# A one-word tile moved from in front of the fp32r weight tiles to behind them

## The edit

`eps_t`, the bias of a few square roots, is declared behind the six weight tiles instead of ahead of them. So the weight tiles begin at a multiple of 64 bytes, and each lies lower by what `eps_t` took. No instruction is added, taken away or put in another place.

```diff
             sb("below_weights", [P, STAGE_WORDS], F32, part)
-            eps_t = sb("eps_t", [P, 1], F32, part)
             w_hi = [sb(f"w_hi{s}", [P, KD, P], F32R, part) for s in range(3)]
             w_lo = [sb(f"w_lo{s}", [P, KD, P], F32R, part) for s in range(3)]
+            eps_t = sb("eps_t", [P, 1], F32, part)
```

## The computation

```python
def trunk(x, ...):
    for i in range(DEPTH):                      # DEPTH = 2
        xn = rmsnorm(x, g_mix[i])
        if i % N_MIXERS == 0:
            y, (C, n, m) = mlstm_mixer(xn, ...)     # xn @ w_in, chunked mLSTM, @ w_out
        else:
            y, v = chunk_mlp_mixer(xn, ...)         # gelu(xn @ w_in), mixing over 128 tokens, @ w_out
        x = x + y
        x = x + swiglu(rmsnorm(x, g_ffn[i]), f_w_gu[i], f_w_down[i])
    return rmsnorm(x, g_final)

def swiglu(xn, w_gu, w_down):                   # D_MODEL = 1024, D_FF = 2816
    g, up = jnp.split(xn @ w_gu, 2, axis=-1)
    return (jax.nn.silu(g) * up) @ w_down
```

## Where the time went without the edit

| | before |
|---|---|
| median of 3 runs | 2758.46 us |
| the profiled execution, its own time | 2762.86 us |
| its span in the trace | 2761.1 us |
| mean granted TensorE clock | 0.996 |
| PE busy | 2731.9 us (99%) |
| DVE, POOL, ACT busy | 1503.8, 1120.4, 736.7 us |

### Its profile

How to read it: one execution, slowest core, us unless ns; L and a number is a source line. 1 busy time by engine, 2 the same in 40 slices (tenths; PEclk the granted TensorE clock), 3 DMA queues, 4 the chain that set the end, 5 groups by cost and what they waited for, 6 DMA issues and landing times.

```text
span 2761.1 us, 48525 instructions
## 1 busy us (share of the span) xinstructions
PE 2731.9 (99%) x18554; PEld 2700.0 (98%) x18554; DVE 1503.8 (54%) x2864; ACT 736.7 (27%) x1482; POOL 1120.4 (41%) x731
## 2 busy tenths in 40 slices
PE   9999999999999999999999999999999999999999
PEld 8899999999999999999999999999999999999999
DVE  4546272985555555557411565600575555555557
ACT  5302021542222222224211311300522222222224
POOL 4232323234444444444333144434244444444441
PEclk9999999999999999999999999999999999999999
DMA  3232212101111111111111121111111111111112
GB/s 108 75 87 49 64 48 71 56 24 48 45 45 46 46 46 46 46 46 53 47 35 35 56 61 46 32 45 38 47 31 46 46 46 46 46 46 46 46 46 88
DMA packets 188209, 139.39 MB, mean 50 GB/s; under 512 B 6899, under 2 KB 176715, under 8 KB 188108
## 3 DMA queue, kind: packets, MB, share of 16 engines
q1 hardware_dynamic: 188108, 137.96, 16.7%
HBM read 127.32 MB, written 10.62 MB: 50 GB/s over the span
## 4 chain that ended last, share of the span: by engine, by line
PE 89%; DVE 7%; ACT 2%; issue 1%; POOL 0%; SPq 0%; DMA 0%; ACTq 0%; DVEq 0%; POOLq 0%
PE ps L1280 33%; PE ps L924 23%; PE ps L1337 17%; PE ps L1412 7%; PE ps L1097 4%; PE ps L1474 1%; DVE xs_lo L2483 1%; DVE p_lo L2726 1%; PE ps L1520 1%; DVE xT L2466 1%; PE ps L1192 1%; DVE xn_lo L2110 1%; PE ps L961 0%; PE ps L1194 0%; DVE xs_lo L2476 0%
## 5 line engine op out<-in xcount | busy, mean ns | idle before, releaser
L1280 PE MATMUL ps<-xs_hi,w_lo 128*128 128x288 f32 x2496 | 740.0, 296 | 0.0
L1280 PE MATMUL ps<-xs_hi,w_hi 128*128 128x288 f32 x2496 | 738.9, 296 | 0.7 <-DVE xs_lo L2476 0.5
L1280 PE MATMUL ps<-xs_lo,w_hi 128*128 128x288 f32 x2496 | 727.8, 292 | 0.0
L847 POOL TENSOR_TENSOR w_lo<-w_raw,w_hi 128x512 fp32r<-128x512 f32 x304 | 403.4, 1329 | 571.9 <-ACT w_hi L1718 571.9
L821 POOL TENSOR_TENSOR w_hi<-w_raw,ones 128x1024 fp32r<-128x1024 f32 x80 | 197.1, 2464 | 745.4 <-PE ps L924 462.8
L1280 PEld LDWEIGHTS ps<-xs_lo,w_hi 128*128 128x128 f32 x2496 | 475.7, 191 | 0.3
L1280 PEld LDWEIGHTS ps<-xs_hi,w_hi 128*128 128x128 f32 x2496 | 468.9, 188 | 1.6 <-issue 1.4
L1280 PEld LDWEIGHTS ps<-xs_hi,w_lo 128*128 128x128 f32 x2496 | 467.7, 187 | 0.0
L1718 ACT ACTIVATE w_hi<-w_raw 128x512 fp32r<-128x512 f32 x304 | 190.4, 630 | 779.7 <-POOL w_raw L873 244.4
L2466 DVE TENSOR_TENSOR xT<-xT,ps 128x384 f32<-128x384 f32 x528 | 286.0, 553 | 194.0 <-PE ps L1337 188.0
L1337 PE MATMUL ps<-hg_hi,w_hi 128*128 128x384 f32 x1008 | 339.8, 337 | 3.5 <-DVE hg_lo L2458 3.5
(11 more groups left out here) (334 smaller groups left out, 4915.1 us busy)
## 6 DMA issues: line engine op xcount, KB each, us to landing
w_raw<-in_f_w_gu_dram SPq DMA_DIRECT2D x88, 512.0 KB, 3.8
w_raw<-in_f_w_down_dram SPq DMA_DIRECT2D x44, 512.0 KB, 3.5
w_raw<-in_b_w_in_dram SPq DMA_DIRECT2D x32, 512.0 KB, 3.9
w_raw<-in_a_w_in_dram SPq DMA_DIRECT2D x24, 512.0 KB, 5.2
w_raw<-in_b_w_out_dram SPq DMA_DIRECT2D x16, 512.0 KB, 3.7
out_dram<-y_out SPq DMA_DIRECT2D x9, 512.0 KB
x_in<-in_x_prompt_dram SPq DMA_DIRECT2D x8, 512.0 KB, 6.2
c_nat<-in_state_C_dram SPq DMA_DIRECT2D x8, 512.0 KB, 8.6
```

The costliest lines, as they stand in the source:

```text
L847: nc.gpsimd.tensor_tensor(left(layer, w_lo, pos), src, left(layer, w_hi, pos).bitcast(F32), ALU.subtract).then_inc(left_lo, 1)
L1280: ins = pe.matmul(out, left(layer, w, pos)[:, k, :], r[:, s, x, k, :], start=(first and k == 0 and m == 0), stop=(last_one and k == KH - 1 ...
```

## A guess before measuring

TensorE, busy 99% of the span, was taken to bound the kernel, through the distance from one matmul to the next. 18,554 matmuls times 0 ns left the forecast at 2758 us, range 2748 to 2765.

## Timing with the edit

The edit cost 0.52% of the run time.

| | before | after |
|---|---|---|
| median | 2758.53 us (6 runs, 2756.29 to 2759.77) | 2772.87 us (6 runs, 2770.58 to 2775.03) |
| ratio | | 1.0052, 95% interval 1.0042 to 1.0062 |
| the profiled execution, its own time | 2762.86 us | 2773.55 us |
| its span | 2761.1 us | 2771.8 us |
| mean granted clock | 0.996 | 0.998 |

The profiled execution of before was 4.3 us above the median of its kernel, so the two traces differ by 10.7 us and the medians by 14.3.

A forecast was written before the change was run, and what follows sets the result against it.

The forecast's parts named there:

- a comparison of shifted with straight tiles: Lines 924, 1280, 1337 load shifted weights, lines 1097, 1412 load straight tokens and stream shifted weights; loads claimed 188 ns either way.
- extra of 11 to 14 ns: Time each TensorE matmul takes beyond one column per 2.4 GHz cycle; any cost of crooked weight tiles would be in it.
- 18,554 matmuls times 0 ns: Over all TensorE matmuls, the change was claimed to remove nothing that could be priced.
- The way to the other side: Shifted loads and streams each add a line; 2 ns off 18,000 matmuls gives 36 us, 2722 us; faster by over 0.2%: 0.16.
- Slower: Outcome with only chance behind it, such as a bank shared by reads and writes at the new addresses; chance 0.09.

## Looking back

### Why the prediction was wrong

The main cause: moving the one word lowered the weight tiles by 32 bytes against the token tiles, and TensorE, which streams the one while it loads the other, then took 120.0 instead of about 117 to 118 ns from one matmul of 256 columns to the next, and 133.3 instead of 132.2 for 288 columns. Each round of 336 matmuls of the FFN's gate and up products went from 44.43 to 44.79 us, 20 times, and the whole kernel from 2758.5 to 2772.9 us. That it is the distance between the two groups of tiles, and not the alignment of the weights, was shown by three kernels. With the weight tiles at the very addresses of the changed kernel but the tokens also 32 bytes lower, the time was 2758.1 us; with the changed kernel moved as a whole by 32 bytes, so that its weights are again off a multiple of 64, it was 2773.3 us. With the weight tiles placed in front of the token tiles at an even distance, and all else that is read or written beside them at other distances, it was 2773.4 us.

**What bounds the kernel.** The prediction said that TensorE bounds it throughout and that only the distance from matmul to matmul can move the end. That was right: PE busy rose from 2731.9 to 2741.7 us, and the difference is in the distances. The profiled execution of the kernel before was 4.3 us above the median, so the changed kernel is better compared with the one that has the weights at the same addresses and the tokens lower (1.2 us above): there the sums of the distances from start to start differ by 7.4 us for the gate and up products of the FFN and by 4.3 and 2.5 us for the two products in which 256 words of a weight tile stream. That makes 14.2 us, beside 14.3 between the two spans (2757.6 and 2771.8 us) and 14.8 between the medians. The rest evens out: the 384-column products of the FFN differ by 0.1 us, those of the mixers by 1.6 us, which a stretch of low granted clock took in that trace (their usual steps are 173 and 174 ns in both), and the transposes at the end and what follows them give back 0.5, short products with the ones tile 0.8.

**The step that failed.** The prediction took the trace of before to hold a comparison of shifted with straight tiles: lines that load from the shifted weights against lines that load from the straight tokens, 188 ns each, with much the same extra of 11 to 14 ns. From that it concluded "18,554 matmuls times 0 ns". But in both kinds of line one of TensorE's two reads was on a weight tile and the other on a token tile, 32 bytes apart in phase, and only the roles were exchanged. The trace of before had no pair of reads at an even distance, which is what the change makes. The comparison held still just the quantity that the change moves.

**The clue that was passed over.** The extra was 11.1 ns for 256 columns, 12.2 for 288 and 13.6 for 384, and it was called much the same. It is not: with the tiles at an even distance it is 13.3 ns, or 32 cycles, for all three, as the changed kernel shows (120.0, 133.3 and 173.3 ns, the last from 24.96 us for 144 matmuls of 384 columns in the FFN). So 256 and 288 columns were getting something back before, 2.2 and 1.1 ns of each matmul, and that was there to be lost. That 13.3 ns was the whole of it could not be read from the trace of before; that the extra was unequal could. The Trainium skill, "TensorE: Matmul & The Clock Gate", section "Step-by-step: what each phase is for", says that TensorE has two independent read ports, so that loading the next weights takes nothing from the running matmul's reads. By that rule the change would have cost nothing; the runs here differ from it, since the same instructions took 2758.1 or 2772.9 us by how the two operands' tiles lie to each other.

**The way to the other side.** It was looked for among faster outcomes, an extra that alignment takes away, at 2722 us. Nothing was won. Slower got little weight, with a bank shared by reads and writes as its only support. Chance would be the wrong word for it: the loss is there in each of the three kernels with an even distance. It does not come from writes into the weight tiles: with the writes going to the same addresses the time changed with the place of the tokens, and the matmuls of the gate and up products were 132.3 ns apart while POOL was busy and 132.2 while it was idle. That it is TensorE's own two reads that meet is what this leaves; no view shows the reads themselves.

**The size.** 10,080 of the matmuls have 256 or 288 columns (7,488, 1,728 and 864), and a nanosecond on each of them is already 10 us, 0.37% of the kernel. The range of 2748 to 2765 us left 7 us above the forecast, 0.7 ns for each of these, which no row of a mean duration, rounded to a nanosecond, could bear out.

**What stays open.** The rule behind the distances. A distance from the token tiles to the weight tiles with a remainder of 0 modulo 512 gives even steps at three placements; 32 gives 2758 us at two, though in one of them the 256-column steps were 1.1 ns longer than in the other; 64 gives 2768 us, with the 384-column products slower; 32 to the other side gives 2775 us; and weights of which half are at 0 and half at 32 give 2769.5 us, with the 288-column products faster than anywhere else and the 384-column ones slower. So it is no matter of multiples of 64 bytes, and it depends on the number of columns too. How the memory is divided to make this so was not shown. Whether the 32 cycles could be hidden wholly by some distance was not tried.

### What to carry to other kernels

Where TensorE is the bound and its matmuls are short, the place of a tile is part of the kernel: a word put in or taken out in front of the weight tiles moved this one by 0.5% with no instruction changed. Measure from start to start, in sums over hundreds of matmuls, and not by mean durations: one kind of load fell from 191 to 188 ns in the very products that got slower. Alignment of one operand is not the thing to look at: try some distances between the stationary and the moving tiles, and keep what the products with the most matmuls like best, since different column counts want different distances.

### What the runs showed of the hardware that was not expected

- Back to back, with a weight load for each matmul of fp32r data, TensorE started a matmul every 120.0, 133.3 and 173.3 ns for 256, 288 and 384 columns when the distance of the tiles left no remainder modulo 512: as many cycles of 2.4 GHz as columns, and 32 more. The granted clock was 1.00 in these stretches.
- At other distances the steps become uneven, from 113 to 123 ns for 256 columns and from 127 to 138 ns for 288, in a pattern that repeats over the blocks of a tile; the mean was lower by up to 3.3 ns (256 columns, 116.7 ns) or higher (384 columns, 175.6 ns for 144 matmuls of the FFN, single steps up to 185, with the one word between `w_hi` and `w_lo`).
- A tile of one word took a slot of 32 bytes per partition, which is why moving it shifted the tiles by 32 bytes and not by 4.
